# Encoder layer on eight cores: value, output and query weights in 24 transfers of 2 MB instead of 48 of 1 MB

## The chip, the cores and the metric

The kernel runs on the 8 cores of one Trainium2 chip. All cores run the same program, each on its own 32 of the 256 tokens, and none waits for another. The metric is device time in microseconds (us) of the slowest core. Each core reads all of its weights from memory (HBM) into its on-chip memory (SBUF, 128 partitions).

## What is computed

One layer of an encoder for 256 tokens of width 2048, in float32:

```python
h = layer_norm(x, ln_emb_g, ln_emb_b)
proj = h @ w_in                              # q, k, v of 12 dilated and 4 differential heads
...
mix = concat([dil_out, od]) @ w_out
h = layer_norm(DEEPNORM_ALPHA * h + mix, ln1_g, ln1_b)
q = h @ peer_w_query                         # (T, 8 heads, 2, 128)
s = einsum('thcd,hcnd->thcn', q, sub_keys)   # scores against 2 x 128 keys per head
...                                          # top 16 of each half, top 16 of the 256 sums: idx
a = g * gelu(einsum('tkd,td->tk', expert_u[idx], x))
ffn = einsum('tk,tkd->td', a, expert_v[idx])
h = layer_norm(DEEPNORM_ALPHA * h + ffn, ln2_g, ln2_b)
```

Each token picks 8 x 16 experts out of 16384, and each expert is a row of 2048 numbers in `peer_u` and one in `peer_v`.

## The kernel before

**Tiles and the ring.** All large weights are cut on the host into 80 tiles of 128 partitions x 2048 numbers: 8 KB for each partition, 1 MB in all. They pass through a ring of 12 slots (`SLOTS`), tile n into slot n % 12. In the order in which they are used, tiles 0 to 31 are the weights of queries and keys (`w_k_rot`, `w_q`, `w_k`), tiles 32 to 47 the value weights (`w_v`, from `V0` = 32), tiles 48 to 63 the output weights (`w_out`, from `O0` = 48), and tiles 64 to 79 the query weights of the expert stage (`w_query`, from `E0` = 64).

**Who loads.** SyncE (SP) issues all 80 loads in a loop in the block `sync`: for tile n it waits until tile n - 12 has been used (`wait_used`, the count `w_used` that TensorE raises), and `load` issues one DMA into the slot. Each slot has its own semaphore `w_in[slot]`; a user waits for it in `wait_tile`. After tile 59 SP issues the load of the sub-keys (`keysT`, 1 MB). SP carries nothing else until the output.

**Who uses.** TensorE (PE) runs through the tiles in order. `weights_of_queries(b)` uses three key tiles and gives them back at once; `queries` gives back one at a time. In the value stage, `whole_z(d)` weighs a block of the tokens by the attention (lines 1277 to 1279) and `values(kt)` multiplies by value tile kt (line 1302) and gives it back, one block behind. The output stage takes one tile of `w_out` at a time through `tiles_of_32` (line 1064), and a layer norm follows. The query stage takes `w_query` in two halves (u = 0: tiles 64 to 71, u = 1: tiles 72 to 79), 16 matmuls for each tile (line 1377). After each half the scores are computed, and VectorE (DVE) picks 16 experts for each of two heads in each quarter of the partitions: 16 columns of `pick_row` for u = 0, 16 for u = 1 (up to line 1023).

**The gathers.** GpSimd (POOL) issues 64 indirect DMAs (line 513), each a gather of 128 rows of 8 KB, 1 MB: 32 of `peer_u`, then 32 of `peer_v`. They go into 18 places: 6 free ones and the 12 slots of the ring, once the last tiles in them have been used. DVE forms the dot product of each `peer_u` gather (line 1048), PE adds up each `peer_v` gather (line 1064 again, with `spread_coef`). After the last one come a sum of statistics, the last layer norm on DVE (lines 953 to 972) and the store of 256 KB.

The loop of SP and the wait of a user before the change:

```python
for tile in range(ALL_TILES):
    if tile >= SLOTS:
        wait_used(sp, tile - SLOTS)
    load(sp, tile)
    if tile == O0 - 1 + SLOTS:
        sp.dma_start(keysT[:], keys_t).then_inc(keys_in, 16)
...
def wait_tile(eng, tile):
    eng.wait_ge(w_in[tile % SLOTS], 16 * (tile // SLOTS + 1))
```

Of the kernel before, what the change touches and what calls it, by code (L numbers as in the profile page):

```python
# [33 lines left out]
P = 128  # L34
D = 2048
# [37 lines left out]
TILES = KT  # L73
# [12 lines left out]
V0 = Q0 + PAIRS * GROUP  # L86
O0, E0 = V0 + TILES, V0 + 2 * TILES
# [3 lines left out]
SLOTS = 12  # L91
# [18 lines left out]
def rot_tile(i):  # L110

    return i * (1 + QUERIES_PER_ROT)
# [55 lines left out]
def encoder_layer(nc, x, emb_gb, constants, w_k_rot, w_k, w_q, w_v, w_out, w_query, head_gain, lambdas, ln_gains,  # L168
# [5 lines left out]
    def take(name, shape, dt=F32):  # L174
        size = 4 * int(np.prod(shape[1:]))
        t = nc.alloc_sbuf_tensor_at(name, shape, dt, offset=at[0])
        at[0] += size + -size % 32
        return t

    def over(name, shape, offset, dt=F32):  # L180
        return nc.alloc_sbuf_tensor_at(name, shape, dt, offset=offset)
# [38 lines left out]
    RING = at[0]  # L220
    ring = [take(f"ring{i}", [P, D]) for i in range(SLOTS)]

    ring_lo = [over(f"ring_lo{i}", [P, D], RING + 4 * D * rot_tile(i), F32R) for i in range(ROT_TILES)]
    assert at[0] <= 224 * KB, at[0]

# [59 lines left out]
    ALL_TILES = E0 + TILES  # L285
# [9 lines left out]
    def f(ap):  # L295
# [3 lines left out]
    sem = nc.alloc_semaphore  # L299
# [3 lines left out]
    const_in, gain_h_in, lam_in, gain_rows_in, keys_in = (sem(n) for n in (  # L303
        "const_in", "gain_h_in", "lam_in", "gain_rows_in", "keys_in"))
    w_in = [sem(f"w_in{s}") for s in range(SLOTS)]
    w_used = sem("w_used")
    fills, map_zeros = sem("fills"), sem("map_zeros")

# [33 lines left out]
    def load(eng, tile):  # L342
        if tile < FRONT:
            i, j = divmod(tile, 1 + QUERIES_PER_ROT)
            source = w_k_rot[i] if j == 0 else w_q[i * QUERIES_PER_ROT + j - 1]
        elif tile < V0:
            pair, j = divmod(tile - Q0, GROUP)
            source = w_q[pair * QUERY_TILES + j] if j < QUERY_TILES else w_k[pair * PAIR * KEY_TILES + j - QUERY_TILES]
        else:
            source = next(array[tile - first] for array, first in (  # L350
                (w_query, E0), (w_out, O0), (w_v, V0)) if tile >= first)
        return eng.dma_start(slot(tile)[:], source).then_inc(w_in[tile % SLOTS], 16)

    def slot(tile):
        return ring[tile % SLOTS]

    def wait_tile(eng, tile):

        eng.wait_ge(w_in[tile % SLOTS], 16 * (tile // SLOTS + 1))

    def wait_used(eng, tile):

        i, j = divmod(tile, 1 + QUERIES_PER_ROT)
        if tile < FRONT and j == 0:
            eng.wait_ge(k_used, (i + 1) * (KT // ROT_TILES))
        elif tile < FRONT:
            eng.wait_ge(w_used, i * QUERIES_PER_ROT + j)
        else:
            eng.wait_ge(w_used, tile - ROT_TILES + 1)
# [99 lines left out]
    with nc.Block() as block:  # L469

        @block.sync
        def _(sp):
            x_v = x.rearrange("(t p) d -> p t d", p=P)
            for t in range(T):
                sp.dma_start(h[:, t, :], x_v[:, t, :]).then_inc(x_in[t], 16)
            for tile in range(ALL_TILES):
                if tile >= SLOTS:
                    wait_used(sp, tile - SLOTS)
                load(sp, tile)
                if tile == O0 - 1 + SLOTS:  # L480

                    sp.dma_start(keysT[:], keys_t).then_inc(keys_in, 16)
            sp.wait_ge(final_done, 1)
            sp.dma_start(out, final[:]).then_inc(stored, 16)
            sp.wait_ge(stored, 16)
# [33 lines left out]
        def _(act):  # L519
# [10 lines left out]
            def weight_hi(kt):  # L530
                wait_tile(act, rot_tile(kt // (KT // ROT_TILES)))
                if kt >= HI_BUFS:
                    act.wait_ge(k_used, kt - HI_BUFS + 1)
                nc.scalar.copy(w_hi[:, kt % HI_BUFS, :], rot_weights(kt)).then_inc(wk_hi, 1)
# [525 lines left out]
        def _(pe):  # L1060
# [60 lines left out]
            def queries(pair, tile):  # L1121
                per_tile = KT // QUERY_TILES
                for kt in range(tile * per_tile, (tile + 1) * per_tile):
                    wait_tile(pe, query_tile(pair, kt))
                    for n in range(N):
                        c = (kt % per_tile * N + n) * PAIR * DH
                        ins = nc.tensor.matmul(bank[Q_BANKS[pair]][n * OWN:(n + 1) * OWN, 0:PAIR * DH], own_hT[:, kt, :],  # L1127
                                               slot(query_tile(pair, kt))[:, c:c + PAIR * DH],
                                               start=(kt == 0), stop=(kt == KT - 1))
                ins.then_inc(w_used, 1)  # L1130
# [41 lines left out]
            def weights_of_queries(b):  # L1172
                pe.wait_ge(q_rest_copied, pair_of(b) + 1)
                for t in range(KEY_TILES):
                    wait_tile(pe, key_tile(b, t))
# [7 lines left out]
                for step in range(N):  # L1183
                    if step > 0:
                        pe.wait_ge(qw_stepped, b * (N - 1) + step)
                    for r in range(N):
                        rows_r, c = slice(r * BLOCK, (r + 1) * BLOCK), (r - step) % N
                        for n in range(N):
                            if r not in [row_group(n, block) for block in blocks_of(b)]:
                                continue  # L1190
                            first = left[n, c] == len(blocks_of(b))
                            left[n, c] -= 1
                            ins = nc.tensor.matmul(  # L1193
                                bank[QW_BANKS[c]][n * OWN:(n + 1) * OWN, :],
                                qT_rest[rows_r, place_of(b), n * OWN:(n + 1) * OWN],
                                slot(key_tile(b, tile_of(n, r)))[rows_r, c * W:(c + 1) * W],
                                start=first, stop=left[n, c] == 0)
                    if step < N - 1:
                        ins.then_inc(qw_stepped, 1)
# [276 lines left out]
```

## Time and profile before

| What | Value |
|---|---|
| Time, median of 3 runs | 489.55 us (487.58 to 490.34) |
| Profiled execution, its own time | 492.53 us |
| Its span, core 5 (the slowest; all cores 486.2 to 490.7) | 490.7 us |
| PE busy, DVE busy | 300.5 us (61%), 185.7 us (38%) |
| Moved by DMA | 155.51 MB, mean 317 GB/s |
| Of it by SP's queue (q1) | 87.30 MB |
| Of it by POOL's queue (q0, the gathers) | 67.11 MB |

A page of the profile shows one execution on the slowest core. Its second part cuts the span into 40 slices of 12.3 us, with the busy share of each engine, the share of time in which the 16 DMA engines had a packet, and the GB/s that they moved. A packet here is one contiguous piece, at most 8 KB in the loads and gathers of this kernel. The trace can be asked for any stretch: windows of time, the DMAs that were issued in a stretch with their time to landing, and the instructions in order of time.

### The profile page before, as it was taken

What the parts mean: (1) busy time and instruction counts of PE and PEld (TensorE: products, weight loads), DVE (VectorE), ACT (ScalarE), POOL (GpSimd) and SP (SyncE); (2) the same over time, 40 slices, a digit from 0 to 9 for tenths busy, and PEclk for the clock granted to TensorE, in tenths of its full rate; (3) what the DMA queues carried; (4) which work ended last, traced back from release to release, by engine and by line L of the source; (5) the groups of instructions that cost most, each with busy time, mean ns of one, the idle gap of its engine ahead of it and who ended that gap; (6) DMA issues with size and microseconds to landing.
All of it is one profiled execution on the core that took longest, in us unless ns stands there. A gap on an engine that the chain in (4) does not pass through costs nothing.

```text
span 490.7 us, 5880 instructions; the slowest of 8 cores (486.2 to 490.7 us)
## 1 busy us (share of the span) xinstructions
PE 300.5 (61%) x2512; PEld 139.9 (29%) x2512; DVE 185.7 (38%) x364; ACT 65.4 (13%) x153; POOL 84.2 (17%) x75
## 2 busy tenths in 40 slices
PE   5699978989799999976657431000000465666653
PEld 2266615676368777210213110000000000000000
DVE  2857456430534322100204239999777300000002
ACT  1423304320324221300002011000000100000000
POOL 0100000000000000000000565886433333200000
PEclk9999969999999999795665755555555555555555
DMA  8999999999996799999999999999999999999991
GB/s 211 296 335 339 337 346 324 324 296 297 319 340 241 217 311 345 333 341 342 339 339 321 336 327 343 330 343 330 343 339 337 339 337 317 338 338 337 339 349 65
DMA packets 21782, 155.51 MB, mean 317 GB/s; under 512 B 2422, under 2 KB 2678, under 8 KB 2934
## 3 DMA queue, kind: packets, MB, share of 16 engines
q1 hardware_dynamic: 12096, 87.30, 53.9%
q0 software_dynamic: 9216, 67.11, 40.2%
q10 hardware_dynamic: 444, 0.72, 0.6%
q8 instruction: 20, 0.33, 0.2%
q14 instruction: 6, 0.05, 0.0%
HBM read 154.86 MB, written 0.26 MB: 316 GB/s over the span
## 4 chain that ended last, share of the span: by engine, by line
PE 44%; another core or an unknown queue 24%; DMA 24%; DVE 4%; ACT 1%; issue 1%; SPq 0%; POOL 0%
PE bank L1064 15%; DMA ring<-w_query 14%; DMA ring<-w_k 6%; PE bank L1193 5%; DMA ring<-w_q 4%; PE bank L1302 3%; PE bank L1224 2%; PE bank L1127 2%; PE bank L1277 2%; PE bank L1225 2%; PE bank L1226 2%; PE bank L1070 2%; PE bank L1278 1%; PE bank L1279 1%
## 5 line engine op out<-in xcount | busy, mean ns | idle before, releaser
L1064 PE MATMUL bank<-rows,spread_coef 128*32 128x512 f32 x256 | 61.9, 1060 | 120.1 <-DMA rows<-peer_v,pick_row 120.1
L1048 DVE CUSTOM_DVE_ANT_0 rows<-rows,x_rep 128x2048 f32<-128x2048 f32 x32 | 72.2, 2288 | 11.4 <-DMA rows<-peer_u,pick_row 11.4
L1064 PEld LDWEIGHTS bank<-rows,spread_coef 128*32 128x32 f32 x256 | 6.4, 140 | 175.4 <-DMA rows<-peer_v,pick_row 175.4
L513 POOL DMA_INDIRECT rows<-peer_u,pick_row x32 | 46.4, 1449 | 51.2 <-DVE pick_row L1023 43.1
L953 DVE BATCH_NORM_STATS2 wide_stats<-bank 128x6 f32<-128x512 f32 x2 | 1.4, 698 | 132.0 <-PE bank L1064 132.0
L513 POOL DMA_INDIRECT rows<-peer_v,pick_row x32 | 34.4, 1075 | 61.5 <-PE bank L1064 31.3
L1377 PE MATMUL bank<-ring,h1T 128*32 128x256 f32 x256 | 23.9, 526 | 18.4 <-DMA ring<-w_query 15.2
L499 POOL TENSOR_TENSOR rms<-rms,mhalf 128x4 f32<-128x4 f32 x1 | 1.0, 1011 | 180.0 <-DVE rms L945 180.0
L1193 PE MATMUL bank<-ring,qT_rest 32*32 32x512 f32 x416 | 25.6, 670 | 5.9 <-DMA ring<-w_k 3.3
L1064 PE MATMUL bank<-ring,mixT 128*32 128x512 f32 x128 | 19.8, 764 | 8.5 <-DMA ring<-w_out 8.5
L1127 PE MATMUL bank<-ring,own_hT 128*32 128x256 f32 x256 | 18.0, 400 | 1.8 <-DMA ring<-w_q 1.8
L1377 PEld LDWEIGHTS bank<-ring,h1T 128*32 128x32 f32 x256 | 9.4, 143 | 32.0 <-DMA ring<-w_query 20.7
L1302 PE MATMUL bank<-ring,zT 128*32 128x128 f32 x512 | 17.2, 275 | 0.4 <-ACT zT L646 0.4
L986 DVE MAX8 top_v<-key_s 128x8 f32<-128x128 f32 x4 | 1.0, 285 | 43.2 <-ACT key_s L667 43.2
L1078 PE MATMUL bank<-emb_row,one_row 1*128 1x512 f32 x16 | 13.2, 970 | 5.5 <-DMA emb_row<-emb_gb 5.5
L1224 PE MATMUL bank<-hT,qwT_even 128*128 128x256 f32 x48 | 15.1, 314 | 1.8 <-DVE neg_max L847 1.8
L1277 PE MATMUL bank<-probsT_parts,z_h 128*128 128x512 f32 (+2 forms) x38 | 15.6, 410 | 0.0
L1302 PEld LDWEIGHTS bank<-ring,zT 128*32 128x32 f32 x512 | 13.1, 109 | 5.4 <-issue 5.2
L916 DVE TENSOR_TENSOR z_h<-h,z_h 128x256 fp32r<-128x256 f32 x16 | 6.5, 423 | 21.1 <-ACT z_h L627 21.1
L1116 PE MATMUL bank<-w_hi,hT 128*128 128x512 f32 x32 | 14.0, 438 | 0.0
L1278 PE MATMUL bank<-probsT_parts,z_h 128*128 128x512 f32 (+2 forms) x38 | 14.0, 367 | 0.0
L1070 PE MATMUL bank<-cst,qw 128*128 128x128 f32 x80 | 12.0, 275 | 3.1 <-DVE qwT_odd L837 1.1
(190 smaller groups left out, 446.3 us busy)
## 6 DMA issues: line engine op xcount, KB each, us to landing
ring<-w_q SPq DMA_DIRECT2D x16, 1024.0 KB, 28.3
ring<-w_v SPq DMA_DIRECT2D x16, 1024.0 KB, 12.4
ring<-w_out SPq DMA_DIRECT2D x16, 1024.0 KB, 15.0
ring<-w_query SPq DMA_DIRECT2D x16, 1024.0 KB, 32.6
ring<-w_k SPq DMA_DIRECT2D x12, 1024.0 KB, 20.7
ring<-w_k_rot SPq DMA_DIRECT2D x4, 1024.0 KB, 29.4
h<-x SPq DMA_DIRECT2D x2, 1024.0 KB, 9.5
keysT<-keys_t SPq DMA_DIRECT2D x1, 1024.0 KB, 19.0
```

The lines of the kernel that those rows point to most:

```text
L513: nc.gpsimd.indirect_dma_start(rows[g % ROW_SLOTS][:], None, peer_u if g < PICKS else peer_v, bass.IndirectOffsetOnAxis(pick_row[:, k:k + ...
L1048: nc.vector.tensor_tensor_reduce(u_rows[:], u_rows[:], x_rep[:], 1.0, 0.0, ALU.mult, ALU.add, pre[:, k:k + 1]).then_inc(dotted, 1)
L1064: ins = nc.tensor.matmul(out_bank[n * OWN:(n + 1) * OWN, :], stationary, tile[:, n * W:(n + 1) * W], start=start, stop=stop)
L1070: ins = nc.tensor.transpose(out_bank[:, i * P:(i + 1) * P], src[:, i * P:(i + 1) * P], ident)
L1116: nc.tensor.matmul(bank[b][:], high, w_high, start=(kt == 0), stop=False)
L1127: ins = nc.tensor.matmul(bank[Q_BANKS[pair]][n * OWN:(n + 1) * OWN, 0:PAIR * DH], own_hT[:, kt, :], slot(query_tile(pair, kt))[:, c:c + PA ...
L1193: ins = nc.tensor.matmul(bank[QW_BANKS[c]][n * OWN:(n + 1) * OWN, :], qT_rest[rows_r, place_of(b), n * OWN:(n + 1) * OWN], slot(key_tile(b ...
L1224: nc.tensor.matmul(score_bank(b), w_high, high, start=(kt == 0), stop=False)
L1277: nc.tensor.matmul(o, high, p_high, start=(k == 0), stop=False)
L1278: nc.tensor.matmul(o, high, p_low, start=False, stop=False)
L1302: ins = nc.tensor.matmul(bank[b][n * OWN:(n + 1) * OWN, 0:DH], zT[:, kt, i * P + n * OWN:i * P + (n + 1) * OWN], slot(V0 + kt)[:, c:c + DH ...
L1377: ins = nc.tensor.matmul(bank[QUERY_BANK[u]][n * OWN:(n + 1) * OWN, 0:2 * P], h1T[:, i, n_of * OWN:(n_of + 1) * OWN], slot(tile)[:, c:c + ...
```

## The change

The 48 tiles from `V0` on are loaded in 24 pairs. The host lays the two tiles of a pair side by side, so that each partition has 16 KB in one piece in memory, and one DMA of 2 MB fills two neighbouring slots of the ring (tile n is even, and so is its slot). Each pair of slots has a new semaphore `pair_in`. SP waits, before a pair, until the later of the two tiles that lay in its slots has been used. A user of either tile waits for the whole pair. `keysT` is issued after the pair of tiles 60 and 61 instead of after tile 59. Tiles 0 to 31, the gathers and all that PE, DVE, ACT and POOL compute stay as they are.

```diff
+    ring_pair = [over(f"ring_pair{i}", [P, 2 * D], RING + 8 * D * i) for i in range(SLOTS // 2)]
...
+    pair_in = [sem(f"pair_in{s}") for s in range(0, SLOTS, 2)]
...
-            source = next(array[tile - first] for array, first in (
+            place, (array, first) = tile % SLOTS // 2, next((array, first) for array, first in (
                 (w_query, E0), (w_out, O0), (w_v, V0)) if tile >= first)
+            return eng.dma_start(ring_pair[place][:], array[(tile - first) // 2].rearrange("p a d -> p (a d)")).then_inc(pair_in[place], 16)
...
     def slot(tile):
+        if tile >= V0:
+            return ring_pair[tile % SLOTS // 2][:, tile % 2 * D:(tile % 2 + 1) * D]
         return ring[tile % SLOTS]
...
-        eng.wait_ge(w_in[tile % SLOTS], 16 * (tile // SLOTS + 1))
+        if tile >= V0:
+            earlier = (V0 - 1 - tile // 2 * 2 % SLOTS) // SLOTS + 1
+            eng.wait_ge(pair_in[tile % SLOTS // 2], 16 * (tile // SLOTS + 1 - earlier))
+        else:
+            eng.wait_ge(w_in[tile % SLOTS], 16 * (tile // SLOTS + 1))
...
-            for tile in range(ALL_TILES):
+            for tile in (*range(V0), *range(V0, ALL_TILES, 2)):
                 if tile >= SLOTS:
-                    wait_used(sp, tile - SLOTS)
+                    wait_used(sp, tile - SLOTS if tile < V0 else tile + 1 - SLOTS)
                 load(sp, tile)
-                if tile == O0 - 1 + SLOTS:
+                if tile == O0 + SLOTS:
 
                     sp.dma_start(keysT[:], keys_t).then_inc(keys_in, 16)
...
     def tiles(m):
-        return a(np.asarray(m).reshape(TILES, P, D))
+        return a(np.asarray(m).reshape(TILES // 2, 2, P, D).transpose(0, 2, 1, 3))
```

On SP, the loads that refill the ring while the value stage runs, before the change (tiles 44 to 49; the number behind `ring` is the slot):

```order
L352 DMA ring8_84<-w_v 128x2048 [waits w_used]
L352 DMA ring9_85<-w_v 128x2048 [waits w_used]
L352 DMA ring10_86<-w_v 128x2048 [waits w_used]
L352 DMA ring11_87<-w_v 128x2048 [waits w_used]
L352 DMA ring0_76<-w_out 128x2048 [waits w_used]
L352 DMA ring1_77<-w_out 128x2048 [waits w_used]
```

The same place after it, with pairs 44/45 to 52/53 (the number behind `ring_pair` is the pair of slots):

```order
L354 DMA ring_pair4_92<-w_v 128x4096 [waits w_used]
L354 DMA ring_pair5_93<-w_v 128x4096 [waits w_used]
L354 DMA ring_pair0_88<-w_out 128x4096 [waits w_used]
L354 DMA ring_pair1_89<-w_out 128x4096 [waits w_used]
L354 DMA ring_pair2_90<-w_out 128x4096 [waits w_used]
```

Each wait of the second kind is for the use of one tile more than the first of its two loads waited for before: pair 44/45 waits for tile 33, where tile 44 waited for tile 32.

On SP, around the load of the sub-keys before the change (tiles 58 to 61):

```order
L352 DMA ring10_86<-w_out 128x2048 [waits w_used]
L352 DMA ring11_87<-w_out 128x2048 [waits w_used]
L482 DMA keysT_136<-keys_t 128x2048
L352 DMA ring0_76<-w_out 128x2048 [waits w_used]
L352 DMA ring1_77<-w_out 128x2048 [waits w_used]
```

And after it (pairs 56/57 to 62/63):

```order
L354 DMA ring_pair4_92<-w_out 128x4096 [waits w_used]
L354 DMA ring_pair5_93<-w_out 128x4096 [waits w_used]
L354 DMA ring_pair0_88<-w_out 128x4096 [waits w_used]
L491 DMA keysT_142<-keys_t 128x2048
L354 DMA ring_pair1_89<-w_out 128x4096 [waits w_used]
```

The sub-keys now stand behind tiles 60 and 61, 2 MB later in the queue.

## Rows read from the trace of the kernel before

**Rows 1.** The page, part 2: rates in 40 slices of 12.3 us.

```profile
DMA  8999999999996799999999999999999999999991
GB/s 211 296 335 339 337 346 324 324 296 297 319 340 241 217 311 345 333 341 342 339 339 321 336 327 343 330 343 330 343 339 337 339 337 317 338 338 337 339 349 65
```

**Rows 2.** DMA view, 171 to 285 us: totals, then queue, packets, MB, share.

```profile
DMA packets 5211, 38.03 MB, mean 334 GB/s; under 512 B 576, under 2 KB 576, under 8 KB 576
...
q1 hardware_dynamic: 5000, 36.37, 95.1%
...
q8 instruction: 7, 0.11, 0.4%
```

**Rows 3.** DMA view, 285 to 482 us.

```profile
DMA packets 9017, 65.63 MB, mean 333 GB/s; under 512 B 1008, under 2 KB 1008, under 8 KB 1008
```

**Rows 4.** Windows: stretch and length, then engines, PE clock, DMA share, GB/s.

```profile
152.00:154.00 2.00, 2.00 (x15) 1.95 (x14) 0.43 (x2) 0.20 (x1) 0.00 (x0) 1.00 1.03 426
154.00:156.00 2.00, 1.32 (x9) 1.00 (x8) 0.70 (x3) 0.83 (x4) 0.00 (x0) 1.00 0.49 176
156.00:158.00 2.00, 2.00 (x16) 2.00 (x15) 0.30 (x2) 0.00 (x0) 0.00 (x0) 1.00 0.01 4
...
160.00:162.00 2.00, 2.00 (x51) 1.62 (x42) 0.85 (x2) 0.81 (x2) 0.00 (x0) 1.00 0.04 8
162.00:164.00 2.00, 2.00 (x26) 1.37 (x22) 0.05 (x1) 0.29 (x2) 0.00 (x0) 1.00 0.57 115
164.00:166.00 2.00, 2.00 (x34) 1.54 (x26) 1.02 (x2) 0.19 (x1) 0.00 (x0) 1.00 1.00 381
```

**Rows 5.** Timeline of SP: start us, length us, the loads of tiles 44, 45, 47.

```profile
160.38 0.33 SPq L352 DMA_DIRECT2D ring<-w_v  x1
...
162.22 0.73 SPq L352 DMA_DIRECT2D ring<-w_v  x1
...
167.43 0.33 SPq L352 DMA_DIRECT2D ring<-w_v  x1
```

**Rows 6.** DMA view of two issues: tiles 44 and 45, us to landing.

```profile
ring<-w_v SPq DMA_DIRECT2D x1, 1024.0 KB, 6.8
...
ring<-w_v SPq DMA_DIRECT2D x1, 1024.0 KB, 9.0
```

**Rows 7.** Timeline of SP: loads of tiles 38 to 40, then 41 to 43.

```profile
128.82 1.79 SPq L352 DMA_DIRECT2D ring<-w_v  x3
...
141.28 1.54 SPq L352 DMA_DIRECT2D ring<-w_v  x3
```

**Rows 8.** DMA view, 128 to 131 us: tiles 38 to 40, median us to landing.

```profile
ring<-w_v SPq DMA_DIRECT2D x3, 1024.0 KB, 15.4
```

**Rows 9.** Timeline of PE: last tile of w_out, layer norm, w_query of u = 0, scores.

```profile
231.42 1.94 PE L1064 MATMUL bank<-ring,mixT 128*32 128x512 f32 x8 [1.40 <-DMA ring<-w_out]
...
238.84 4.60 PE L1377 MATMUL bank<-ring,h1T 128*32 128x256 f32 x48 [0.68 <-ACT h1T L657]
...
256.23 1.94 PE L1377 MATMUL bank<-ring,h1T 128*32 128x256 f32 x16 [1.06 <-DMA ring<-w_query]
...
262.73 1.08 PE L1395 MATMUL bank<-keysT,queryT 128*32 128x128 f32 x16
```

**Rows 10.** Timeline of POOL: the first gather.

```profile
273.57 1.15 POOL L513 DMA_INDIRECT rows<-peer_u,pick_row  x1 [37.43 <-DVE pick_row L1023]
```

**Rows 11.** DMA view, 278 to 279 us: queues, packets, MB, share.

```profile
q1 hardware_dynamic: 32, 0.26, 84.2%
q0 software_dynamic: 6, 0.05, 15.9%
```

**Rows 12.** Timeline of PE: w_query tiles 78 and 79.

```profile
278.33 1.93 PE L1377 MATMUL bank<-ring,h1T 128*32 128x256 f32 x16 [1.85 <-DMA ring<-w_query]
284.17 1.08 PE L1377 MATMUL bank<-ring,h1T 128*32 128x256 f32 x8 [3.90 <-DMA ring<-w_query]
```

**Rows 13.** Chain of waits at the end: start us, length us, what.

```profile
481.88 1.98 PE bank L1064 x8
```

More of the change, by code:

```diff
@@ L1455 @@
         "w_query": tiles(np.asarray(peer_w_query)[0].reshape(KT // 2, 2, P, N, UNITS, 2 * P)
-                         .transpose(4, 0, 2, 1, 3, 5)),
+                         .transpose(4, 0, 2, 1, 3, 5).reshape(TILES, P, D)),
         "head_gain": a(np.repeat(np.stack([np.asarray(dil_norm_g)[0], np.asarray(subln_g)[0]])[None], P, axis=0)),
```

## The prediction

> **What bounds the kernel now.** I read the page's slices first, then windows of a few microseconds where they show a dip, then SP's timeline and the times to landing there, and last the chain at the end.
>
> The slices [rows 1] show a kernel that waits for memory. From the fifteenth slice (about 172 us) to the end of the gathers the 16 DMA engines always have a packet, and the rate stays between 311 and 349 GB/s, whichever engine computes. The totals agree: 334 GB/s while the weights come in [rows 2], 333 GB/s for the gathers of scattered rows [rows 3]. Between the landing of tile 45 (issued at 162.22, 9.0 us to landing [rows 5, 6]: 171.2) and the last gather, on which PE starts at 481.88 [rows 13], lie 34 tiles, the sub-keys and 64 gathers: 99 transfers of 1 MB in 310.7 us, 3.14 us each. PE needs 1.98 us for a gather [rows 13], so it is never the slower one there. Whatever delays this queue arrives at the end, and so does whatever makes it faster.
>
> The last hole in the queue is before that [rows 4]: at 154 us the share of the DMA engines falls, from 156 to 162 it is nearly nothing, and at 164 to 166 it is full again. All 12 slots then hold value tiles that PE hasn't used. SP can issue tile 44 at 160.38, when tile 32 has been used, and tile 45 at 162.22 [rows 5]. Between the first issue and the first packets lie about 2 us.
>
> **Part by part.** *The refill of the ring.* Pair 44/45 waits for tile 33, so its load is issued at 162.22 instead of 160.38: 1.84 us later. Before, 2 MB took from 160.38 to 171.2, 10.8 us; the same from 162.22 ends at 173.1. The next pair waits for tile 35, which was used at 167.43, where tile 47 was issued [rows 5]. That is 5.7 us before 173.1, so the DMA engines have the next pair before they finish this one. PE gives a value tile back every 2.6 us (tiles 45 to 47: 5.21 us for two [rows 5]), a pair every 5.2 us, and a pair takes 6.3 us to move; the queue grows as before and doesn't run dry again. Term: +1.84 us, all of it on the path. No cover is there, since the queue that begins here is the one that ends the kernel. The other cores run the same program with the same ring, so I expect the same of each.
>
> *The first fill with value tiles.* Pair 40/41 waits for tile 29, which is used only at 141.28; before, tile 40 was the third load of the group at 128.82 [rows 7]. Tile 39 landed at about 129.2 + 15.4 = 144.6 [rows 8], and a load issued at 141.28 has packets from 143.3 on, so the queue doesn't run dry: 1.3 us are left. If it does, the hole of 6 us behind it [rows 4] takes the delay. Cost 0, and it would take more than 6 us to show.
>
> *Waiting for whole pairs.* PE gives tile 32 back at 160.38 and reaches tile 44 some 12 x 2.6 us later, at about 190; it lands at 173. Cost 0. In the output stage PE waits for each tile. The last two of `w_out` now land together, so PE does 2 x 1.94 us behind the landing instead of one [rows 9]. The layer norm, and with it the start on `w_query` at 238.84, is 1.84 + 1.94 us later. The last pair of u = 0 lands at 256.23 + 1.84 = 258.1, the pairs before it 6.3 us apart: 251.8, 245.5, 239.2. PE needs 1.53 to 1.94 us for a tile [rows 9], so from 242.6 it does 64/65 by 245.7, 66/67 by 249 and 68/69 by 255.7, all before 258.1. Hidden. Its cover is the queue itself; without it it would cost 1.94 us. At the end of u = 0 the same happens: the scores, and so the picks and the first gather (273.57 [rows 10]), come 1.84 + 1.94 us later, at 277.4. What covers that is the second half of `w_query`, still in SP's queue. The first gather's packets appear at 278 to 279 [rows 11], so about 282.5 with the change. Alone, SP's queue would end 3.14 us behind tile 78 (278.33 [rows 12]): 281.5, and with the refill's delay 283.3. So 0.8 us of cover is left: cost 0, but this is the thinnest place (rival C). The picks of u = 1 have 16 gathers of 3.14 us in front of them.
>
> *Sub-keys.* They now stand behind tiles 60 and 61, 6.3 us later. Tiles 64 to 66, behind them in the queue, have landed by 243 [rows 9], and the keys are read at 262.73 [rows 9]. Cost 0.
>
> *Fewer issues, fewer semaphores.* SP issues 24 loads fewer. It isn't waited for: each was issued long before its packets moved. Cost 0.
>
> *The size of the packets.* This is what isn't in the trace: packets of 16 KB into the ring. 18 pairs behind the hole move 37.7 MB, 113 us at 334 GB/s, so each 1% of rate is 1.1 us. The best slice with a full share is 349 GB/s [rows 1]: 108.1 us, -4.9 us. The slowest behind the hole is 311: 121.4 us, +8.3 us. A far end on the slow side is the instruction queue, whose packets are of 16 KB (0.11 MB in 7): 0.4% of 16 engines x 114 us is 7.3 us, 15 to 16 GB/s for each engine, where SP's queue shows 36.37 MB in 95.1% of it, 1735 us, which is 21.0 [rows 2]; at that rate +38 us. But these don't go into the ring. The far end on the fast side is 426 GB/s, which these engines reach with 8 KB packets for 2 us at 152 [rows 4]: -24 us. I take 0: the engines can do 426 with the packets they have, so at 334 something outside them is the limit, and tiles in order and scattered rows get the same from it.
>
> The Trainium skill ("DMA: Bandwidth & Descriptors", section Bandwidth) gives 341 GB/s for transfers of 1 MB and 425 for 16 MB, and puts it down to some 2 us of fixed cost for each. By that rule 24 transfers fewer would be worth up to an estimated 48 us. The trace speaks against it here: a transfer into an empty queue takes 6.8 us to land [rows 6], yet the transfers land 3.14 us apart, so their fixed parts overlap. The skill ("HBM Reference", Specifications) also gives about 358 GB/s as a core's share when both cores of a memory stream; by that ceiling the most that packets could bring is an estimated 7.6 us. That 333 and 334 lie below it for both kinds of transfer fits.
>
> **The sum.** The profiled execution took 492.5 us; +1.84 + 0 makes 494.4. It is 3.0 us above the median of the runs, so against the median: 489.55 + 1.84 = 491.4 us, 0.4% more. A change of less than 0.5% (2.4 us) is about what a measurement of this kernel can't tell from none.
>
> **The rivals.**
> - **B, faster: bigger packets raise the rate.** At 349 GB/s, -4.9 + 1.84: 486.5 us. For it: the rate with a full share does vary, from 311 to 426. Against it: two unlike streams at 333 and 334. Beyond 349 the gain is lost at the first gather: it starts 22 us behind tile 71's landing (256.2 to 278.3), 24 with the change, and 8 tiles at 349 last 24.0. Chance 0.15.
> - **C, slower by a hole before the first gather.** If the picks are 1 to 2.5 us later than worked out, the queue is empty before the gathers come: about 1.5 us more, 492.9 us. It decides from a first gather after 278.2 us. For it: 0.8 us of cover. Against it: the engines don't finish together, so the hole wouldn't be whole. Chance 0.15.
> - **D, slower: packets of 16 KB move more slowly.** At 311 GB/s, 499.7 us; from a loss of 0.6% on, the time is over the 0.5% bound. For it: the instruction queue's rows. Chance 0.12.
> - **E, nothing.** A pair restarts an empty queue better than two single loads: the first 2 us have a share of 0.57 [rows 4]. If the 2 MB take 9.0 us instead of 10.8, the 1.84 us are won back: 489.6 us. Against it: the queue holds tile 45 in time as it is. Chance 0.08.
>
> **How the numbers follow.** The forecast has 0.50; with a rate within 1.5% of before it spans 489.7 to 493.1, of which about 0.30 lies within 0.5% and 0.19 above. C gives 0.11 above and 0.04 within, D is above, E within, B 0.12 below and 0.03 within, and 0.01 of the forecast is below. Sum: faster 0.13, within 0.5% 0.45, slower 0.42. The range reaches down to 487.0, where rival B is nearly whole, and up to 495.5, which takes in C and the mild half of D.
>
> **What would show it.** Right: SP issues pair 44/45 one value tile later, about 1.8 us after the moment for the first, at the same stage of PE; the share of the DMA engines is full from there on; the rate from 173 to 287 us is within 1.5% of 334 GB/s; the last gather lands 1.8 us later, and the 6 us behind it are as before. B and D show in that rate alone. C shows as a window with a share below 0.9 near 282 us. Wrong would be: a fill that runs dry by more than 6 us at 141, a `w_query` stage in which PE isn't done with six tiles when the last pair of u = 0 lands, or a hole anywhere behind 173 us.

## The result, and the profile after

| What | Before | After |
|---|---|---|
| Time, median (22 runs each) | 488.15 us | 489.33 us |
| Ratio of the times, 95% interval | | 1.0026 (1.0015 to 1.0038) |
| Profiled execution, its own time | 492.53 us | 490.19 us |
| Its span, slowest core | 490.7 us | 488.4 us (core 2) |

The change costs 0.26%, some 1.3 us. (The ratio leaves out one run of before, 497.5 us, in a slower state of the chip.) The two profiled executions don't show the cost: one execution of a core differs from the next by several us, and the slowest of eight counts. What they show is where the queue stands still, and how fast it moves otherwise.

The page of the changed kernel, parts 2 and 3, with the same slices as in [rows 1]:

```profile
DMA  8999999989987499999999999999999999999991
GB/s 224 272 344 345 341 344 342 335 276 294 301 313 293 137 354 314 346 337 340 338 344 341 353 337 347 337 312 342 344 349 340 341 344 321 340 344 335 346 350 81
DMA packets 18325, 155.50 MB, mean 318 GB/s; under 512 B 2038, under 2 KB 2294, under 8 KB 2550
...
q1 hardware_dynamic: 8640, 87.30, 53.2%
```

The bytes are the same. The dip is deeper at the fourteenth slice (137 GB/s where [rows 1] have 217) and shallower at the thirteenth (293 where they have 241), and behind it the share is full again to the end.

Windows of core 2 of the changed kernel (stretch, length, busy time of PE, PEld, DVE, ACT and POOL, PE clock, DMA share, GB/s), to be held against [rows 4]:

```profile
140.00:142.00 2.00, 1.84 (x48) 0.21 (x24) 0.00 (x0) 0.00 (x0) 0.00 (x0) 1.00 1.02 328
142.00:144.00 2.00, 2.00 (x28) 1.87 (x16) 1.29 (x2) 1.48 (x3) 0.00 (x0) 1.00 0.71 213
144.00:146.00 2.00, 2.00 (x20) 2.00 (x19) 1.32 (x2) 0.88 (x3) 0.00 (x0) 1.00 0.81 311
...
156.00:158.00 2.00, 1.97 (x12) 1.97 (x13) 0.49 (x2) 0.43 (x2) 0.00 (x0) 1.00 0.09 37
158.00:160.00 2.00, 1.84 (x16) 1.70 (x14) 0.35 (x1) 0.79 (x3) 0.00 (x0) 1.00 0.00 0
160.00:162.00 2.00, 1.76 (x38) 1.59 (x38) 1.10 (x3) 0.41 (x2) 0.00 (x0) 1.00 0.00 0
162.00:164.00 2.00, 2.00 (x38) 1.60 (x37) 0.42 (x1) 0.89 (x2) 0.00 (x0) 1.00 0.04 8
164.00:166.00 2.00, 2.00 (x37) 1.37 (x36) 0.78 (x2) 0.41 (x1) 0.00 (x0) 1.00 0.30 90
166.00:168.00 2.00, 2.00 (x34) 1.47 (x36) 0.41 (x2) 0.61 (x2) 0.00 (x0) 1.00 0.97 303
```

Two things stand there. The queue now runs thin at 142 to 146, in the first fill, where pair 40/41 waits for tile 29. It does so on the other cores too at about this time, least on core 0 (0.87 at 138 to 140), most on core 7:

```profile
140.00:142.00 2.00, 2.00 (x18) 1.93 (x19) 1.31 (x3) 1.66 (x3) 0.00 (x0) 1.00 0.19 41
```

In the profile of before, the lowest share of any core between 138 and 148 us is 0.91. And the hole of the full ring ends later on the core shown: at 166 instead of 164. These 2 us aren't the change's alone. Core 2 is the latest of its eight here: the first load of the refill went out at 153.7 to 163.2 us on the eight cores, and in the profile of before at 157.3 to 160.4. How much the change delays the refill can't be read from two executions; the experiments have to say it.

SP's timeline on core 2 (start us, length us) around the first fill and the refill, for [rows 5, 7]:

```profile
129.79 13.33 SPq L354 DMA_DIRECT2D ring_pair<-w_v  x3
...
163.21 0.33 SPq L354 DMA_DIRECT2D ring_pair<-w_v  x1
...
168.42 0.33 SPq L354 DMA_DIRECT2D ring_pair<-w_v  x1
```

And the DMA view of the two refills (KB each, us to landing), for [rows 6]:

```profile
ring_pair<-w_v SPq DMA_DIRECT2D x1, 2048.0 KB, 11.1
...
ring_pair<-w_v SPq DMA_DIRECT2D x1, 2048.0 KB, 11.5
```

Pair 44/45 goes out at 163.21 and lands at 174.3; the next follows at 168.42, before it has landed. The DMA view of 173 to 285 us, for [rows 2]:

```profile
DMA packets 2789, 38.04 MB, mean 340 GB/s; under 512 B 306, under 2 KB 306, under 8 KB 306
...
q1 hardware_dynamic: 2572, 36.36, 95.4%
```

340 GB/s, against 334 in the profile of before, which is 1.8% more. Whether that is the packets or the execution, one profile can't say.

The end of u = 0 and the first gather, in the timelines of PE and POOL, for [rows 9, 10]:

```profile
258.07 3.49 PE L1386 MATMUL bank<-ring_pair,h1T 128*32 128x256 f32 x32 [3.20 <-DMA ring_pair<-w_query]
...
263.98 0.64 PE L1404 MATMUL bank<-keysT,queryT 128*32 128x128 f32 x16
...
274.37 1.15 POOL L522 DMA_INDIRECT rows<-peer_u,pick_row  x1 [34.69 <-DVE pick_row L1032]
```

And the windows where SP's queue hands over to the gathers:

```profile
276.00:278.00 2.00, 1.86 (x20) 0.94 (x24) 0.00 (x0) 0.00 (x0) 1.70 (x2) 0.50 1.07 344
278.00:280.00 2.00, 1.78 (x20) 0.44 (x12) 0.00 (x0) 0.00 (x0) 1.39 (x2) 0.50 0.99 344
280.00:282.00 2.00, 0.00 (x0) 0.00 (x0) 0.00 (x0) 0.00 (x0) 1.42 (x2) 0.50 0.91 307
282.00:284.00 2.00, 0.12 (x4) 0.12 (x8) 0.00 (x0) 0.00 (x0) 1.67 (x2) 0.50 0.99 336
```

PE does 32 matmuls behind the landing of the last pair, as worked out, and the handover has no hole: the lowest window from 276 to 290 us on any of the eight cores is this 0.91. The first gather came at 274.37, and not at 277.4, and on the other seven cores earlier still. One reason is PE's granted clock. The same group of four matmuls behind the last tile of u = 0, in the profile of before (core 5, its granted clock at 0.50, the lower level of 1.2 GHz, from 250 to 264 us) and after:

```profile
258.10 2.08 PE L1363 MATMUL bank<-h,cst 32*128 32x512 f32 x4
```

```profile
261.49 1.13 PE L1372 MATMUL bank<-h,cst 32*128 32x512 f32 x4
```

From 258 to 264 us the mean granted clock was 0.50 on all eight cores of before, and 0.50 to 1.00 (2.4 GHz) on those of the changed kernel. In the profile of before again (e1 below) it was 0.50 to 0.99, so this too is the execution and not the change.

### The profile page after: what moved, and what is told of

Same layout as the page of the kernel before. It is cut to its first block, busy times and chain, and to the rows that moved or that the text cites. A ratio compares the mean times of both kernels' runs of the same rounds, so it can differ in the third digit from the quotient of the medians.

```text
span 488.4 us, 5856 instructions; the slowest of 8 cores (480.6 to 488.4 us)
## 1 busy us (share of the span) xinstructions
PE 299.1 (61%) x2512; PEld 141.0 (29%) x2512; DVE 185.7 (38%) x364; ACT 65.6 (13%) x153; POOL 98.5 (20%) x75
## 4 chain that ended last, share of the span: by engine, by line
PE 44%; DMA 34%; POOL 7%; another core or an unknown queue 7%; DVE 4%; issue 2%; ACT 1%; SPq 0%
PE bank L1073 14%; DMA ring_pair<-w_query 14%; DMA rows<-peer_v,pick_row 10%; POOL rows L522 7%; DMA ring<-w_k 6%; PE bank L1202 6%; DMA ring<-w_q 4%; PE bank L1311 3%; PE bank L1136 3%; PE bank L1233 2%; PE bank L1286 2%; PE bank L1079 2%; PE bank L1235 2%; PE bank L1234 2%
## 5 line engine op out<-in xcount | busy, mean ns | idle before, releaser
L522 POOL DMA_INDIRECT rows<-peer_v,pick_row x32 | 49.2, 1538 | 44.5 <-PE bank L1073 30.5
L1386 PE MATMUL bank<-ring_pair,h1T 128*32 128x256 f32 x256 | 24.2, 543 | 18.7 <-DMA ring_pair<-w_query 15.5
L1073 PE MATMUL bank<-ring_pair,mixT 128*32 128x512 f32 x128 | 20.6, 800 | 11.2 <-DMA ring_pair<-w_out 11.2
L1386 PEld LDWEIGHTS bank<-ring_pair,h1T 128*32 128x32 f32 x256 | 10.1, 149 | 31.8 <-DMA ring_pair<-w_query 19.3
L1311 PE MATMUL bank<-ring_pair,zT 128*32 128x128 f32 x512 | 17.2, 276 | 0.4 <-ACT zT L655 0.4
L1286 PE MATMUL bank<-probsT_parts,z_h 128*128 128x512 f32 (+2 forms) x38 | 15.6, 411 | 0.0
L1311 PEld LDWEIGHTS bank<-ring_pair,zT 128*32 128x32 f32 x512 | 13.1, 110 | 5.4 <-issue 5.2
L1287 PE MATMUL bank<-probsT_parts,z_h 128*128 128x512 f32 (+2 forms) x38 | 14.0, 367 | 0.0
L1288 PE MATMUL bank<-probsT_parts,z_h 128*128 128x512 f32 (+2 forms) x38 | 13.9, 367 | 0.0
```

The costliest lines, as they stand in the source:

```text
L522: nc.gpsimd.indirect_dma_start(rows[g % ROW_SLOTS][:], None, peer_u if g < PICKS else peer_v, bass.IndirectOffsetOnAxis(pick_row[:, k:k + ...
L1073: ins = nc.tensor.matmul(out_bank[n * OWN:(n + 1) * OWN, :], stationary, tile[:, n * W:(n + 1) * W], start=start, stop=stop)
L1286: nc.tensor.matmul(o, high, p_high, start=(k == 0), stop=False)
L1287: nc.tensor.matmul(o, high, p_low, start=False, stop=False)
L1288: ins = nc.tensor.matmul(o, low, p_high, start=False, stop=(k == T - 1))
L1311: ins = nc.tensor.matmul(bank[b][n * OWN:(n + 1) * OWN, 0:DH], zT[:, kt, i * P + n * OWN:i * P + (n + 1) * OWN], slot(V0 + kt)[:, c:c + DH ...
```

## The experiments

Three things could make up the cost: the waits of SP for two slots, the waits of the users for whole pairs, and the packets. e1 to e4 part the waits from the packets, e5 to e8 part the waits by their place. e1 to e4, e5 to e8, and e9 with m1 to m3 ran on three different chips, where the kernel before took 488.03, 493.87 and 487.66 us; so only ratios are compared. Each run is given with its ratio to the kernel before on the same chip, and with one reading of its profiled execution: the DMA share of 150 to 190 us, mean of the eight cores, which is the size of the hole around the refill.

| Run | Ratio (95% interval) | DMA share, 150 to 190 us |
|---|---|---|
| before (its first profile) | 1 | 0.82 |
| the changed kernel | 1.0026 (1.0015 to 1.0038) | 0.80 |
| e1 before again | 0.9994 (0.9975 to 1.0012) | 0.84 |
| e2 waits for pairs, packets of 8 KB | 1.0031 (1.0007 to 1.0054) | 0.81 |
| e3 transfers of 2 MB, packets of 8 KB | 1.0030 (1.0006 to 1.0053) | 0.80 |
| e4 pair 44/45 apart | 1.0017 (0.9999 to 1.0035) | 0.81 |
| e5 pairs from tile 56 on only | 0.9992 (0.9978 to 1.0006) | 0.84 |
| e6 pairs in the first fill only | 0.9998 (0.9980 to 1.0016) | 0.84 |
| e7 pairs at the refill only | 1.0043 (1.0025 to 1.0060) | 0.80 |
| e8 tile 44 loaded 4.4 us later | 1.0082 (1.0062 to 1.0102) | 0.70 |
| e9 tiles 44 to 51 apart | 0.9991 (0.9972 to 1.0010) | 0.87 |

e1, e5, e6 and e9 can't be told from the kernel before, and e4 barely. The last column has one execution of each kernel, cores of one execution differ there by up to 0.15, and the kernel before itself has 0.82 and 0.84. So 0.80 doesn't differ clearly from 0.82; 0.70 does.

**e1, the kernel before again.** No edit.

> The kernel before, unchanged, beside itself on one chip. Every theory expects a ratio of 1.000 within 0.2%. It gives the time and the span of each core for comparison: in the profile of the changed kernel the cores lay 480.6 to 488.4 us apart, in the one of before 486.2 to 490.7. If the changed kernel alone spreads the cores, this one stays within about 5 us; if the chip or the execution does it, it spreads by 8 to 10 us as well.

Ratio 0.9994. Its cores span 475.7 to 486.4 us in the profiled execution, 10.7 us apart. So the spread of 7.8 us in the profile of the changed kernel isn't the change's doing.

**e2, the waits alone.** The kernel before, with SP and the users waiting as for pairs, and the sub-keys issued after tile 61:

```diff
-                    wait_used(sp, tile - SLOTS)
+                    wait_used(sp, (tile | 1 if tile >= V0 else tile) - SLOTS)
...
-        eng.wait_ge(w_in[tile % SLOTS], 16 * (tile // SLOTS + 1))
+        for t in (tile & ~1, tile | 1) if tile >= V0 else (tile,):
+            eng.wait_ge(w_in[t % SLOTS], 16 * (t // SLOTS + 1))
```

> 48 transfers of 1 MB with packets of 8 KB, as before, but both tiles of a pair wait for the use of the later slot, and users wait for both tiles. Theory 1 (the refill of the ring starts one value tile later, and the queue carries that to the end): +1.8 us, ratio 1.0038; the changed kernel's +1.3 us then holds a gain of 0.5 us from its packets. Theory 2 (the cost lies in the packets of 16 KB, the waits are hidden): 0, ratio 1.000. Theory 3 (both, the packets neither gain nor cost): the same +1.3 us as the changed kernel.

+1.5 us (0.3 to 2.6). There is a cost with the waits alone, SP's and the users' together; theory 2 is out. The interval holds both 1.8 and 1.3, so theory 3 stays.

**e3, 2 MB without larger packets.** The changed kernel with the old layout in memory:

```diff
-            return eng.dma_start(ring_pair[place][:], array[(tile - first) // 2].rearrange("p a d -> p (a d)")).then_inc(pair_in[place], 16)
+            return eng.dma_start(ring_pair[place][:].rearrange("p (a d) -> p a d", a=2), array[tile - first:tile - first + 2].rearrange("a p d -> p a d")).then_inc(pair_in[place], 16)
```

> The changed kernel with its 24 transfers of 2 MB, its waits and its semaphores, but the two tiles of a pair lie apart in memory as before, so packets are of 8 KB. Theory 1: +1.8 us, as in the run with the waits alone, if the 16 KB packets gained 0.5 us, and +1.3 us if they did nothing. Theory 2: 0.

+1.5 us (0.3 to 2.6), like e2. This run differs from the changed kernel in its packets only, and its interval holds the changed kernel's 1.3 us. So in the time of the whole kernel a gain from the packets isn't shown.

**e4, the first refill apart.** The changed kernel with a list `APART` of pairs that are loaded as two single transfers, each when its slot is free, and waited for on `w_in`:

```diff
+APART = (V0 + SLOTS,)
...
+            if tile // 2 * 2 in APART:
+                return eng.dma_start(slot(tile), array[(tile - first) // 2][:, tile % 2, :]).then_inc(w_in[tile % SLOTS], 16)
...
-                    wait_used(sp, tile - SLOTS if tile < V0 else tile + 1 - SLOTS)
+                    wait_used(sp, tile - SLOTS if tile < V0 or tile // 2 * 2 in APART else tile + 1 - SLOTS)
```

> The changed kernel, with tiles 44 and 45 alone loaded by two transfers of 1 MB, each when its own slot is free, so that the refill starts as early as before; the other 46 tiles stay in 23 pairs with packets of 16 KB. Theory 1: the 1.8 us are won back, -0.5 us against before (ratio 0.999). Theory 2 (the cost is in the packets, or in the waits at the ends of the output stage and of the first half of the query weights): still +1.2 us, ratio 1.0025.

+0.8 us, with an interval that just reaches 0 (0.0 to 1.7) and also holds the changed kernel's 1.3: theory 1, as it stood, said -0.5. SP's timeline and the windows of the slowest core, 6, show why:

```profile
160.67 2.16 SPq L356 DMA_DIRECT2D ring_pair<-w_v  x2
167.72 0.33 SPq L357 DMA_DIRECT2D ring_pair<-w_v  x1
172.94 0.33 SPq L357 DMA_DIRECT2D ring_pair<-w_out  x1
```

```profile
166.00:168.00 2.00, 2.00 (x37) 1.37 (x36) 0.43 (x1) 0.89 (x2) 0.00 (x0) 1.00 1.00 225
168.00:170.00 2.00, 2.00 (x38) 1.49 (x36) 0.28 (x1) 0.41 (x1) 0.00 (x0) 1.00 0.82 311
```

Two single loads go out by 162.8, and then nothing until 167.72, where before a third went out 2.6 us earlier. The queue thins again at 168 to 170. Over the eight cores the share of 165 to 175 us is 0.93 here and 0.99 in e1. The reading, argued from this trace: a pair that is issued one value tile (2.6 us) later is free only where the queue holds more than 2.6 us of work. PE gives a tile back every 2.6 us and the DMA engines move it in 3.1, so the queue grows by an estimated half a microsecond for each tile, and two tiles aren't enough. Theory 1 became: pairs cost wherever the queue is short, which is at the refill, and nowhere else. The next four runs ask exactly that, one stretch at a time and with a larger dose.

**e5, pairs from tile 56 on.** `APART = range(V0, V0 + 24, 2)`.

> Only tiles 56 to 79 come in pairs (12 transfers of 2 MB with packets of 16 KB); 32 to 55 are single again, so the first fill and the refill of the ring are as before. Theory 1, as the last runs changed it (pairs cost where the queue is short, since each is issued a value tile later than its first half: at the refill, tiles 44 to about 50, whichever of them are pairs; behind a long queue they cost nothing): no cost, and a gain of up to 0.5 us if packets of 16 KB move faster; -0.5 to 0 us, ratio 0.999 to 1.000. Theory 4 (the cost is PE's wait for whole pairs in the output and query stages, and a later first gather): +1 to +1.5 us.

-0.4 us (-1.1 to +0.3). The waits for whole pairs in the output and query stages, the later picks and the later sub-keys cost nothing that shows, with whatever the packets of these 12 pairs gain in the same number. Theory 4 is out.

**e6, pairs in the first fill.** `APART = range(V0 + 12, E0 + 16, 2)`.

> Only tiles 32 to 43, the first fill with value tiles, come in pairs. Theory 1: the queue may run dry for about 1 us at 141 us, but the full ring behind it takes that up: 0 us, ratio 1.000. Theory 5 (the dry moment in the first fill isn't taken up): +0.5 to +1 us. Theory 4: 0.

-0.1 us (-1.0 to +0.8). The thin moment at 142 us is taken up by the full ring behind it. Theory 5's +0.5 us is inside the interval, its +1 us isn't.

**e7, pairs at the refill.** `APART` holds all but tiles 44 to 55.

> Only tiles 44 to 55, six pairs, come in pairs: the refill. Theory 1: +1.5 to +2 us, ratio 1.003 to 1.004, all of the changed kernel's cost and a little more, as it has few packets of 16 KB. Theory 4: 0. Theory 5: +0.3 to +1 us.

+2.1 us (1.2 to 3.0), in 7 runs. Six pairs alone cost as much as all 24 together (0.7 to 1.9), within the intervals.

**e8, one load later.** The kernel before, with one wait changed (in the profile of before, tile 46 went out at 164.82, 4.4 us behind tile 44):

```diff
-                    wait_used(sp, tile - SLOTS)
+                    wait_used(sp, tile - SLOTS + (2 if tile == V0 + SLOTS else 0))
```

> The kernel before, with one wait changed: tile 44 waits for the use of tile 34 instead of tile 32, so the refill starts about 4.4 us later, and the three loads that have gathered by then go out together. Nothing else is changed. Theory 1 (an empty queue at the refill reaches the end in full): +4.4 us, ratio 1.009; if part of it is made good because three loads then stand in the queue, +3 us. Theories 4 and 5 (a later refill is taken up behind it): under 1 us.

+4.0 us (3.1 to 5.0) for a load 4.4 us later, in 6 runs. SP's timeline and the windows of its slowest core, 7:

```profile
165.31 3.19 SPq L352 DMA_DIRECT2D ring<-w_v  x4
```

```profile
162.00:164.00 2.00, 2.00 (x30) 1.43 (x22) 0.43 (x1) 0.56 (x2) 0.00 (x0) 1.00 0.00 0
164.00:166.00 2.00, 2.00 (x38) 1.49 (x37) 1.02 (x2) 0.41 (x1) 0.00 (x0) 1.00 0.00 0
166.00:168.00 2.00, 2.00 (x37) 1.40 (x36) 0.43 (x1) 0.89 (x2) 0.00 (x0) 1.00 0.23 57
```

The hole reaches beyond 166, and 320 us later nearly all of the delay is in the time. That shows that this queue is the path from here to the end.

**m1 to m3, the packets by themselves.** Kernels that leave out all computation, with SP's loads alone, on all eight cores: 251.7 MB through the ring, with a full queue. m2 and m3 load two tiles at once; in m2 they lie apart in memory, in m3 side by side. m1:

```python
for _ in range(ROUNDS):                       # 5
    for i in range(0, 48, STEP):              # STEP = 1; 2 in m2 and m3
        array = (w_v, w_out, w_query)[i // 16]
        if n >= places:
            sp.wait_ge(landed[n % places], 16 * (n // places))
        sp.dma_start(ring[n % places][:], array[i - 16 * (i // 16)]).then_inc(landed[n % places], 16)
        n += 1
```

> A kernel that leaves out all computation: SP loads the 48 tiles of the value, output and query weights five times over, 240 transfers of 1 MB with packets of 8 KB, 12 slots of the ring, each slot loaded again once its last load has landed; all eight cores. The queue is always full. At the 334 to 341 GB/s of the full kernel: 251.7 MB in 738 to 754 us. It is the measure for the next two.

> The same load, all computation left out, in 120 transfers of 2 MB whose packets are still of 8 KB. Theory P (packet size matters, the size of the transfer doesn't): the time of the first within 0.2%. Theory S (larger transfers are faster): the gain is here already, 0.5 to 1%.

> The same load, all computation left out, in 120 transfers of 2 MB with packets of 16 KB. Theory P: 0.5 to 1% less than the two others, which on the 113 us of pairs in the changed kernel would be the 0.6 to 1.1 us by which it beats the cost of its refill. If packets don't matter: the same within 0.2%.

Medians of 4 runs each: 753.97 us (753.38 to 758.37), 753.88 us (753.4 to 754.7), 748.91 us (746.96 to 749.8). The pages of m1 and of m3:

```profile
DMA packets 34706, 251.95 MB, mean 335 GB/s; under 512 B 3856, under 2 KB 3856, under 8 KB 3984
...
HBM read 251.66 MB, written 0.26 MB: 335 GB/s over the span
```

```profile
DMA packets 17425, 251.94 MB, mean 338 GB/s; under 512 B 1936, under 2 KB 1936, under 8 KB 2064
...
HBM read 251.66 MB, written 0.26 MB: 338 GB/s over the span
```

Same bytes, half the packets: 0.67% less time (748.91 against 753.97), and the ranges don't overlap. The size of the transfer alone gives nothing (753.88). Theory P holds for loads alone. On the 113 us of pairs behind the refill, 0.67% would be an estimated 0.76 us.

The profiles of the whole kernel point the same way. The rate from 190 to 275 us, mean of the eight cores, is 335, 338, 340, 339, 336 and 339 GB/s where packets of 8 KB arrive (before, e1, e2, e3, e6, e8), and 341, 340, 342 and 343 where nearly all are of 16 KB (the changed kernel, e4, e5, e9); e7, which has both kinds there, shows 336. It is one execution of each, on several chips, and the kernel before alone differs by 3 GB/s between two of them, so this supports a gain and doesn't measure it.

**e9, tiles 44 to 51 apart.** `APART = range(V0 + SLOTS, V0 + SLOTS + 8, 2)`; the other 20 pairs stay.

> The changed kernel, with tiles 44 to 51 loaded by eight transfers of 1 MB, each when its own slot is free; the other 20 pairs stay, with packets of 16 KB. Theory 1 (pairs cost only while the queue is short, at the refill; with tile 44 and 45 alone apart the hole only moved to pair 46/47): the cost is gone, -0.5 to 0 us against before, ratio 0.999 to 1.000. If something behind tile 51 costs as well: +1 us.

-0.4 us (-1.4 to +0.5), and the refill's share is 0.87. Eight single tiles let the queue grow by an estimated 4 us, more than the 2.6 us that a pair is late. The cost is gone: the interval ends at +0.5, where the changed kernel's begins at +0.7, and 20 of 24 pairs are still there. It can't be told from the kernel before: its median was 487.71 us beside 487.66. If it keeps a gain of 0.7 us from its packets, this measurement couldn't have shown so.

## Why the prediction was right, and where it failed

The forecast was 491.4 us, 1.84 us more than before. It came out at 489.33 us, some 1.3 us more (0.7 to 1.9). The direction and the place of the cost were right. Two steps of the sum failed and make up the distance of 2.1 us, and a third step misjudged what the distance means:

- **The packets, 0: this is the term of the cost that was mis-sized.** In loads alone they were worth 0.67% (m3 against m1), an estimated -0.76 us here. The reason given for 0 was that 8 KB packets can do 426 GB/s, so something outside the engines is the limit, and gathers and tiles get the same from it. No run shows what that limit is, and m3 shows that the rate under it still moves with the packets: 338 against 335 GB/s over the span. In the whole kernel the size stays open: the rates from 190 to 275 us point the same way, but the times of e3 (+1.5) and of the changed kernel (+1.3) can't be told apart. Rival B had the right sign and six times the size.
- **The base.** 1.4 us of the 2.1 us between 491.4 and 489.33 are not in any term: the forecast was built on 489.55, the median of 3 runs, and the median of 22 was 488.15.
- **What can be told from none.** The prediction held that less than 0.5% (2.4 us) can't, and gave that the largest chance, 0.45. With 22 runs of each kernel the interval was 0.6 us to each side, and 1.3 us stood clear of none.

The other steps:

- **The bound.** SP's and POOL's queue is the path from the refill to the end: shown by e8, 4.0 us in the time for 4.4 us of a later load.
- **The refill, +1.84 us.** The mechanism and the place are right: e2 with the waits alone costs 1.5 us (0.3 to 2.6), e7 with pairs there alone 2.1 us (1.2 to 3.0), and e9, where the first four of these pairs are single tiles, nothing. But the step was told as the delay of one load. e4 took that one away, and by its trace a part of the hole came back at the second pair: it is a delay of each pair until the queue has grown past it. For mending the kernel that matters; whether it makes the term itself larger or smaller than 1.84 us, the intervals don't say.
- **The first fill, 0.** Right in its price (e6), wrong in a step: "the queue doesn't run dry" with 1.3 us left. It does thin out, to a share of 0.71 on the core shown and of 0.19 for 2 us on core 7. The second cover that the text named, the full ring, took it up.
- **Whole pairs and sub-keys, 0.** Right in its price: e5. The place called the thinnest, the first gather with 0.8 us of cover, wasn't put to the test: no core of the profiled execution had its first gather later than 274.37 us, and rival C needed 278.2.
- **The sum.** With the packets' estimate it would have been 1.84 - 0.76 = 1.1 us. But 1.84 itself lies at the edge of the measured 0.7 to 1.9, so the total doesn't prove this split.
- **The sign of the rate.** The prediction wanted it within 1.5% of 334 GB/s, and the changed kernel's 340 lies 1.8% above. It is a weak sign: with packets of 8 KB e2 has 340 as well, from 190 to 275 us.
- **The Trainium skill.** "DMA: Bandwidth & Descriptors", section "Anatomy of one DMA — SWDGE (gpsimd) path", has a fixed cost of some 2 us in each transfer. With a full queue m2 shows none of it in the time: 753.88 against 753.97 us with half the transfers. The rate of the load-only kernels, 335 to 338 GB/s over the span, stays under the 358 or so that the Trainium skill ("HBM Reference", Specifications) has for each core.
- **Rivals C, D and E.** No hole at the first gather, and no slower packets. E wanted the first 2 MB to land in 9.0 us instead of 10.8; the first pair took 11.1, and e7 has the full cost.

What stays open: whether pairs behind a grown queue make the whole kernel faster by the 0.7 us that the packets promise. e5 and e9 both came out 0.4 us below before, within their intervals.

## What to carry to other kernels

When a ring is refilled in larger units, each load waits for its last slot instead of its first. That is free where the queue holds more work than the wait, and costs in full where the queue has just been empty. So look for the last hole in front of the busy stretch, and keep the loads small there until the queue has grown. Behind it large ones cost nothing here; that they gain something in the whole kernel wasn't shown. Before counting on larger packets, measure them with loads alone: here 16 KB instead of 8 KB was worth 0.67%, and larger transfers nothing.

## What I had not expected of the hardware

- A delay of 4.4 us in one load at 160 us came out as 4.0 us at the end, behind some 315 us of a full queue. Within the interval, nothing on the way made it good.
- Halving the number of packets helped a little (0.67%) though 8 KB packets reach 426 GB/s for short stretches [rows 4].
- The spans of the eight cores lie 4.5 to 11 us apart in one execution, though all run the same program (475.7 to 486.4 us in e1, 486.2 to 490.7 in the profile of before), and now one core is the slowest, now another. One profile's time can't show an effect of 1 us. The share of its DMA engines from 150 to 190 us can't either: 1 us is 0.025 of it, and the kernel before has 0.82 and 0.84 in two profiles. It does show the 4 us of e8.
